# Convolution taps loaded as 30 rows and one row instead of 31 rows

## What was changed

The load of the 31 rows of taps becomes a load of rows 0 to 29 and a load of row 30, into the same places, both on ScalarE's queue. The PE waits for eight loads where it waited for seven.

```diff
@@ -1379,7 +1379,7 @@
             turn0(0)
-            pe.wait_ge(s_vec, 7 * 16)
+            pe.wait_ge(s_vec, 8 * 16)
             for k in range(KT):
                 last = nc.tensor.transpose(K.ps[4][:, k * NV:(k + 1) * NV], rows[0:NV, k * P:(k + 1) * P], K.ident[0:NV, 0:NV])
             last.then_inc(s_t, 1)
@@ -1444,7 +1444,8 @@
         @block.scalar
         def _(act):
             a = nc.scalar
-            act.dma_start(rows[V_DW:V_DW + W], d["conv_w_dw"][0]).then_inc(s_vec, 16)
+            act.dma_start(rows[V_DW:V_DW + W - 1], d["conv_w_dw"][0, 0:W - 1]).then_inc(s_vec, 16)
+            act.dma_start(rows[V_DW + W - 1:V_DW + W], d["conv_w_dw"][0, W - 1:W]).then_inc(s_vec, 16)
             act.dma_start(rows[V_MIX:V_MIX + 2], d["norm_mix"]).then_inc(s_vec, 16)
```

## What the kernel has to compute

```python
def conv_module(x, hist, w_pw1, b_pw1, w_dw, b_dw, ln_g, ln_b, w_pw2, b_pw2):
    # x is rmsnorm(x, norm_mix[0]); w_dw is (31, 1024)
    a = x @ w_pw1 + b_pw1
    u = a[..., :D_MODEL] * jax.nn.sigmoid(a[..., D_MODEL:])
    full = jnp.concatenate([hist.astype(u.dtype), u], axis=1)
    c = lax.conv_general_dilated(full, w_dw[:, None, :], window_strides=(1,), padding='VALID',
                                 dimension_numbers=('NWC', 'WIO', 'NWC'),
                                 feature_group_count=D_MODEL) + b_dw
    c = jax.nn.silu(layernorm(c, ln_g, ln_b))
    y = c @ w_pw2 + b_pw2
    return y, full[:, -(CONV_WIDTH - 1):]

# in reference(), for each layer i
yp = yp + mp
yp = yp + hier_moe(rmsnorm(yp, norm_ffn[i]), *mw)
```

## Baseline

| | before |
|---|---|
| median of 3 runs | 1346.27 us (1345.39 to 1348.15) |
| the profiled execution's own time | 1354.11 us |
| its span in the profile | 1352.3 us |
| mean granted clock of the PE | 0.936 |
| PE busy | 1194.2 us (88%) |
| DVE busy | 516.8 us (38%) |
| ACT busy | 271.9 us (20%) |
| POOL busy | 147.4 us (11%) |
| HBM traffic over the span | 240 GB/s |

### Profiler output for the unedited kernel

One profiled execution on the slowest core, in us unless ns is written; L12 is line 12 of the kernel. 1 busy time (PEld: TensorE's weight loads), 2 busy tenths in 40 slices (PEclk: granted clock), 3 DMA queues, 4 the chain that ended last, 5 costly groups with the idle time before them and its releaser, 6 DMA issues. The chain is left out here.

```text
span 1352.3 us, 16041 instructions
## 1 busy us (share of the span) xinstructions
PE 1194.2 (88%) x6238; PEld 686.8 (51%) x6238; DVE 516.8 (38%) x962; ACT 271.9 (20%) x515; POOL 147.4 (11%) x208
## 2 busy tenths in 40 slices
PE   5999997978998878899999887799999799988884
PEld 5776763543343333478888744355545443433332
DVE  2699994124332221300110334267711343322214
ACT  3121225220000000400100123166622200000003
POOL 1400010001222110000000100022200012211100
PEclk9999998997998889999999888789999889989897
DMA  7413106237999999532525079450054569999985
GB/s 207 100 32 117 71 0 237 118 137 312 405 419 420 420 422 407 222 125 99 202 72 182 19 253 324 167 180 1 0 227 181 218 241 418 419 421 420 420 350 214
DMA packets 97793, 310.89 MB, mean 230 GB/s; under 512 B 22034, under 2 KB 52498, under 8 KB 73128
## 3 DMA queue, kind: packets, MB, share of 16 engines
q1 hardware_dynamic: 87206, 287.41, 55.4%
q0 software_dynamic: 9216, 17.85, 3.6%
q10 hardware_dynamic: 1298, 4.62, 0.9%
HBM read 295.56 MB, written 29.02 MB: 240 GB/s over the span
## 5 line engine op out<-in xcount | busy, mean ns | idle before, releaser
L1771 PE MATMUL psum<-arena 128*64 128x512 f32 x1024 | 247.1, 638 | 50.9 <-DMA arena<-moe_w_up 46.7
L1771 PEld LDWEIGHTS psum<-arena 128*64 128x64 f32 x1024 | 81.3, 147 | 191.5 <-issue 186.1
L511 PE MATMUL psum<-arena 128*128 128x272 f32 x512 | 119.5, 397 | 3.3 <-PEq L146 3.3
L1341 PE MATMUL psum<-arena 128*128 128x272 f32 x512 | 121.0, 398 | 1.6 <-DVE arena L1551 1.0
L1785 PE MATMUL psum<-arena 128*64 128x512 f32 x512 | 116.9, 598 | 1.4 <-DVE arena L2183 1.4
L1603 DVE SCALAR_TENSOR_TENSOR arena<-arena,vec 128x512 f32<-128x512 f32 x169 | 113.3, 742 | 0.0
L2177 DVE TENSOR_TENSOR arena<-arena,psum 128x256 f32<-128x256 f32 x32 | 13.5, 421 | 259.9 <-ACT arena L2028 259.9
L511 PEld LDWEIGHTS psum<-arena 128*128 128x128 f32 x512 | 98.2, 192 | 24.0 <-issue 3.5
L1341 PEld LDWEIGHTS psum<-arena 128*128 128x128 f32 x512 | 97.7, 192 | 23.6 <-issue 2.9
L2028 ACT ACTIVATE arena<-psum 128x256 f32<-128x256 f32 x32 | 12.3, 383 | 328.3 <-PE psum L1771 328.3
L1806 POOL DMA_INDIRECT rows_out<-arena x32 | 50.5, 1578 | 150.3 <-DVE arena L2162 150.3
(11 more groups left out here) (279 smaller groups left out, 1386.2 us busy)
## 6 DMA issues: line engine op xcount, KB each, us to landing
arena<-moe_w_gate SPq DMA_DIRECT2D x64, 1024.0 KB, 22.2
arena<-moe_w_up SPq DMA_DIRECT2D x64, 1024.0 KB, 24.3
arena<-moe_w_down SPq DMA_DIRECT2D x64, 1024.0 KB, 28.5
arena<-cache_k SPq DMA_DIRECT2D x32, 512.0 KB, 4.9
arena<-cache_v SPq DMA_DIRECT2D x32, 512.0 KB, 5.1
arena<-sb_w_qkv SPq DMA_DIRECT2D x12, 1024.0 KB, 5.6
arena<-conv_w_pw SPq DMA_DIRECT2D x16, 512.0 KB, 5.5
arena<-rows_out SPq DMA_DIRECT2D x8, 1024.0 KB, 8.6
```

Of the source, the lines that this page charges most:

```text
L511: last = mm(K.ps[bank + n][:, 0:HALF], w[:, k, h * P:(h + 1) * P], HT[:, k, n * HALF:(n + 1) * HALF], start=(k == 0), stop=(k == KT - 1))
L1341: last = mm(K.ps[2 * h + n][:, 0:HALF], K.c_w[ct % 3][:, k, h, :], HT[:, k, n * HALF:(n + 1) * HALF], start=(k == 0), stop=(k == KT - 1))
L1771: last = mm(out[half[q], :].rearrange("t (m f) -> t m f", m=2), xe[:, k, half[q]], w[:, :, k, :], start=(k == 0), stop=(k == KT - 1))
```

## A guess before measuring

The start was taken to wait on one DMA engine carrying the 31-row load; 2.6 us of waiting and 1.3 us of earlier x sum to 3.9 us, giving 1342.4 us, from 1340.2 to 1344.6.

## On the chip

Run time stayed within half a per cent, down by 0.35%.

With the taps loaded as 30 rows and one row the kernel takes 1343.95 us (median of 20 runs, 1336.94 to 1347.47), against 1348.09 us before (20 runs, 1342.22 to 1352.22). The ratio is 0.9965 with a 95% interval from 0.9954 to 0.9975: 4.7 us less, with 3.4 to 6.2 us as the interval (each is one minus the ratio, times 1348.09).

What follows compares the result with a forecast made beforehand.

Steps and rivals of the forecast that it cites:

- The wait for the taps: Between the PE's first block (ends 13.19 us) and the transposes (15.83 us): 2.6 us of waiting go.
- The first block: At the start: the first x block lands about 1.3 us earlier than 7.30 us, and the PE's block with it.
- The extra issue: On ScalarE's queue at the start: about 0.5 us for the added load, falling into time in which ScalarE waits.
- The shift should reach the end: After the projections start: the PE is busy 71.25 of 72.30 us, so the 3.9 us gain should last.
- a lower clock in the last 352 us: Last 352 us: clock 0.89 instead of 0.91 adds 6.6 us, giving 1349.0 us; chance of slower 0.04.
- the tail: From about 10 to 15.4 us: one engine moves the 31-row load at 23 GB/s; this goes if 30 rows spread.

## Afterwards

### Why the prediction was right, and which term it missed

The main cause is the one DMA engine that carries the whole 31-row load: behind it the start of the program waited until 15.8 us. With 29 and 2 rows in place of 30 and 1 the stretch at 23 GB/s, the PE's wait of 2.63 us and the whole time of before came back (ratio to before 1.0000, 0.9986 to 1.0013); with 16 and 15 rows the gain stayed (0.9972, 0.9958 to 0.9987). The change itself gave 0.9965 (0.9954 to 0.9975), 1348.09 to 1343.95 us by the medians. Forecast were 1342.4 us and 3.9 us less; measured 4.1 us less by the medians and 4.7 us by the ratio. The forecast started from a median of three runs, 1346.27 us; from that of the 20 runs the same 3.9 us give 1344.2 us.

The Trainium skill, "DMA: Bandwidth & Descriptors", section "Why a DMA increments its semaphore by 16 and not by 1", says that a load takes the largest number of engines up to 16 that divides its slowest dimension, so 31 and 29 rows take one, 30 and 15 take fifteen, 16 take sixteen. The traces agree: 23 GB/s with 31 and with 29 rows, and no such stretch with the other two splits.

Step by step, for the start of the projections, forecast 3.9 us earlier and measured 6.63 us earlier (27.71 to 21.08 us):

- The wait for the taps, 2.63 us, was forecast to go. It went: the transposes stand directly behind the first block, at 11.06 us instead of 15.83.
- The first block was forecast 1.3 us earlier through the earlier landing of x. It came 1.98 us earlier (9.44 to 7.46). ScalarE's first square began at 5.32 us, the moment its table load ended (4.02 + 1.28), so it no longer waited for x. The forecast took it that on a free engine the blocks land 1.3 us apart instead of 2 to 3. Before, the four squares began 3.00, 2.65 and 2.05 us apart, each waiting for x; after, only the last two waited, and they began 1.97 us apart. So the 1.3 us isn't shown, and the size of this term came out too small by 0.68 us.
- The extra issue was said to fall into waiting time. With x landing early that no longer holds: where the 31-row load went to SyncE's queue and ScalarE issued six loads instead of eight, its table load began at 2.95 us and the first block at 6.61, 0.85 us before that of the change.
- The step that failed is a term left out of the sum: how fast the PE runs after its wait. From the start of the transposes to the start of the other four blocks it took 0.37 us less (15.83 to 18.00 us before, 11.06 to 12.86 after), and the other four blocks 1.49 us less from their start to the start of the projections (9.71 to 8.22). The sum is 1.98 us for the first block's start, 0.07 for its length (3.75 to 3.68), 2.72 between its end and the transposes (2.64 us before; after, they overlap its end by 0.08), 0.37 and 1.49: 6.63 us.

That this term can come from the PE's own pause and not from x was shown by filling the wait of before with matmuls: x landed as before, and the transposes took 0.69 us and the four blocks 7.71 us, as after. The rates can be read in windows of the kernel before (PE busy and matmul records, then clock, DMA share, GB/s):

```profile
18.00:20.00 2.00, 2.00 (x9) 1.00 1.17 326
...
21.60:23.50 1.90, 1.90 (x18) 1.00 1.02 210
```

Nine records of a shape in 2.00 us, and later eighteen in 1.90: half the rate at first, in the ratio of the two levels of 1.2 and 2.4 GHz, behind a pause of 2.63 us, 1.07 us of work and a pause of 1.10 us. The Trainium skill, "TensorE: Matmul & The Clock Gate", part 1, says that the idle PE is throttled to 1.2 GHz and that activity releases it; the filled wait agrees. It doesn't settle all: with the taps spread, the blocks of x held up by small loads ahead of them, and no wait at all between first block and transposes, the four blocks still took 10.23 us, and with 29 and 2 rows the transposes took 0.72 us behind the same wait of 2.63 us. What decides there is open.

A slow stretch saved in the blocks can also turn up in the first projection. That takes 16.62 us in all kernels whose four blocks took 7.71 us, 14.93 or 14.94 us where they took 10.11 to 10.35 us, and in before, with 9.19 us, 16.62 too. The granted clock shows it (windows of before, of after and of 29 and 2 rows, with PE, PEld, DVE, ACT and POOL busy, then clock, DMA share, GB/s):

```profile
28.00:31.00 3.00, 3.00 (x8) 2.17 (x8) 0.00 (x0) 0.00 (x0) 0.00 (x0) 0.50 1.12 333
```

```profile
21.50:24.50 3.00, 3.00 (x8) 2.16 (x8) 0.00 (x0) 0.00 (x0) 0.00 (x0) 0.50 1.22 286
```

```profile
28.10:31.10 3.00, 3.00 (x13) 2.52 (x14) 0.00 (x0) 0.00 (x0) 0.00 (x0) 1.00 1.09 336
```

Turned blocks and first projection together are 9.19 + 16.62 = 25.81 us before, 7.71 + 16.62 = 24.33 after, and 10.14 + 14.93 = 25.07 with 29 and 2 rows. So of the 1.49 us only about 0.7 are left against the kernel with 29 and 2 rows.

One thing took some of the lead back. VectorE's first tap took 1.16 us instead of 0.55, under GpSimd's additions to X that it now overlaps; 0.61 us of the 6.63 went there, and 6.02 us were left at the output product (222.02 to 216.00 us). The Trainium skill, "GPSIMD Engine Reference", section 1, lists the SBUF interfaces as shared with VectorE, with contention for two-port modes and for two SBUF inputs; the slowed taps read one tensor, and which case they are isn't shown here.

"The shift should reach the end" held within the intervals. With two more loads of the same 31 rows ahead of the wait the projections start 14.21 us later, and the time grew by 12.4 us (9.4 to 15.4). For the change, 6.02 us at the output product stand against 4.7 us (3.4 to 6.2) in the whole. The interval holds 6.02, so a loss of 1.3 us isn't shown, nor do later points of the two traces show one of that size: the product behind the attention starts 6.35 us earlier (994.48 to 988.13), and the first expert's product of layer 1 5.72 us (1088.53 to 1082.81).

There is a simpler reading of the 1.3 us, made after all runs were in: the one traced execution of before may have run late at its start. It is the only one of the eight traces in which neither the blocks nor the first projection ran in its shorter time. The kernel with 29 and 2 rows, whose time is that of before, starts its fourth projection at 87.80 us, the trace of before at 89.15. Measured from 87.80, the start of the fourth projection lies inside the interval of the whole time for every kernel:

| kernel | fourth projection starts | against 29 and 2 rows | whole time against before |
|---|---|---|---|
| 29 and 2 rows | 87.80 us | | 0.0 us (1.9 less to 1.8 more) |
| before | 89.15 us | 1.35 us later | |
| the change, 30 and 1 | 83.13 us | 4.67 us earlier | 4.7 us less (3.4 to 6.2) |
| 16 and 15 rows | 83.65 us | 4.15 us earlier | 3.8 us less (1.8 to 5.7) |
| wait filled | 87.69 us | 0.11 us earlier | 1.9 us more (0.3 less to 4.2 more) |
| blocks of x held up | 90.43 us | 2.63 us later | 2.2 us more (0.3 to 4.2) |
| taps behind x | 91.45 us | 3.65 us later | 3.1 us more (0.7 to 5.4) |
| two more 31-row loads | 102.64 us | 14.84 us later | 12.4 us more (9.4 to 15.4) |

Measured from the trace of before, the kernel with the filled wait doesn't fit: 1.46 us ahead, but between 0.3 us less and 4.2 more in the time. One execution of each kernel was traced, so how much of the 6.63 us belongs to that one execution of before isn't shown. By this reading the change is worth about 4.7 us at the start, and filling the wait is worth nothing.

So the nearness of the forecast is in part luck. Its sum for the start was 2.7 us below what the two traces show; it left out the rate of the PE, had x too small, and took off nothing for the longer tap. Its rival, a lower clock in the last 352 us, didn't come: the clock there read 0.92 after and 0.91 before. Two of its figures are slightly off: 0.91 to 0.89 on 298.23 us is 6.7 us and not 6.6, and the rate before the tail ran from 257 to 456 GB/s from the third slice on, and not from 370 to 450.

The rival that lands the blocks of x early and leaves the tail was tested too, with the 31-row load moved behind the blocks on SyncE's queue: the first block 2.83 us earlier, the transposes at 16.00 us instead of 15.83, and the time 3.1 us longer (0.7 to 5.4). The early blocks brought nothing while the taps were still to come. How much each of the two terms, the tail and the late blocks, is worth alone isn't shown, as the weights were then issued earlier and shared the engines with the taps, and the run with x held up disturbed later loads.

### What to carry to other kernels

Look at the DMA rate just before the first long wait of a kernel: a stretch at one sixteenth of the usual rate pointed here to a load whose rows didn't spread. A split by row count (30 and 1, or 16 and 15 instead of 31) removed it, and 29 and 2 didn't. Behind a wait the PE can run at half the rate, but don't count that as gain: here the slow stretch came back in the next product, and filling the wait with matmuls gained no time in the whole. Look for what a shifted start makes overlap. Moving other loads in front of such a one was worth nothing here, while the same engine still had the same bytes to carry. And where a kernel's single executions lie 10 us apart, set a start of a few microseconds against more than one trace.

### What the runs showed of the hardware

- The 31-row load held up the other queue's loads too: ScalarE's first square, which waits for the first block of x, began at 7.30 us with it, and at 4.47 us where it was issued behind the blocks.
- With three 31-row loads ahead, ScalarE's queue took 8.26 us for one issue of 8 KB that takes 0.28 us otherwise, and its table load began at 12.99 us instead of 3.55. What the issue waited for isn't in the trace.
- A window of PE work at half the rate can read 1.00 in the granted clock (9 records in 2.00 us of the kernel before, against 18 in 1.90), while in the kernel with 29 and 2 rows the same kind of stretch read 0.50, with 11 records in 2.00 us:

```profile
20.00:22.00 2.00, 2.00 (x11) 0.50 1.15 267
```

So the counts of records are to be read beside the clock where a stretch is only a few microseconds long.
